# Two chained transformer blocks on one core: pooled groups 2 and 3 on VectorE, other waits of the first block, fillings moved

### What does this kernel compute?

```python
def first_block(...):
    ...
        mx, mc = hybrid_mixer(hx, hc, w_in[layer], ret_decay_logit[layer], ret_gn[layer], w_ret[layer],
                              win_sink[layer], w_win[layer], na_rpb[layer], w_na[layer], w_out[layer], need_ctx)
        x = x + mod_x[:, 2, None] * mx
        hx = modulate(rms_norm(x, g_ffn[layer]), mod_x[:, 3], mod_x[:, 4])
        x = x + mod_x[:, 5, None] * expert_choice_ffn(hx, w_router[layer], w_exp_gate[layer],
                                                      w_exp_up[layer], w_exp_down[layer])
    ...

POOL_WINDOWS = (2, 4, 8, 16)

def multiscale_pool(u):
    ...
    for g, w in enumerate(POOL_WINDOWS):
        lo = jnp.clip(t - w // 2, 0, L)
        hi = jnp.clip(t + w // 2, 0, L)
        cs = csum[..., g * POOL_GROUP:(g + 1) * POOL_GROUP]
        count = (hi - lo).astype(jnp.float32)[None, :, None]
        outs.append((jnp.take(cs, hi, axis=1) - jnp.take(cs, lo, axis=1)) / count)
    return (jnp.concatenate(outs, axis=-1) - uf).astype(u.dtype)

def pool_branch(zz, pool_w, pool_scale):
    B, L, _ = zz['pool_x'].shape
    pooled = multiscale_pool(zz['pool_x']).reshape(B, L, len(POOL_WINDOWS), POOL_GROUP)
    mixed = jnp.einsum('blgi,gio->blgo', pooled, pool_w).reshape(B, L, POOL_WIDTH)
    return mixed * pool_scale * jax.nn.silu(zz['pool_gate'])

def merge_branches(zz, y_mla, y_pool, y_gla, w_bm, w_bp, w_bg, w_out):
    gates = jax.nn.sigmoid(zz['merge'].astype(jnp.float32)).astype(y_mla.dtype)
    g_mla, g_pool, g_gla = jnp.split(gates, N_BRANCH, axis=-1)
    merged = g_mla * (y_mla @ w_bm) + g_pool * (y_pool @ w_bp) + g_gla * (y_gla @ w_bg)
    return merged @ w_out
```

### What was edited?

- **Retention statistics.** The sums of the four heads are taken one by one, with two eighths of the product of `k_w` after each, in a bank of their own.
- **Window attention.** Its tables are asked for before the end of the stage, once their place is free; a head waits only for its own rotation, and the values are waited for at their first use. The neighbourhood attention waits per head too.
- **Output products.** The second tile of `w_out` takes 3 of its 8 parts ahead instead of 6.
- **Pooling.** Groups 2 and 3 are computed on VectorE. GpSimd keeps groups 0 and 1, gives one low part ahead of each and waits for the table of counts after the first of them.
- **Fillings.** The 10, 7, 6, 4 and 4 fillings around the pooling and merge go. There are 5, 2, 2 and 2 new ones in the routing, 3 and 5 before and after the last experts, and in layer 1 there are 7 ahead of chunks 3, 4 and 5 instead of 8 ahead of chunks 3 and 5.
- **Decay product.** It uses all 128 rows, with zeros in the weights outside the 16 that count.

```diff
@@ -632,6 +632,28 @@
         pX = area(24704, 2 * (TOK + 32))
 
 
+        pS2 = (area(PB + 4 * TOK, TOK + 32), area(PB + 6 * TOK + 1600 + 3 * TOK, TOK + 32))
+
+        def pooling(engine, g, u, tmp, with_context, stepped):
+
+            a, w, lo = u, TOK + 32, 0
+            for n in range(g + 1):
+                o = tmp[(n + g) % 2]
+                s1 = 1 if n == 0 else 2 ** (n - 1)
+                s2 = 0 if n == 0 else 2 ** (n - 1)
+                new = lo + s1
+                stepped(engine.tensor_tensor(o[:, new:w - new], a[:, new - s1:w - new - s1],
+                                             a[:, new + s2:w - new + s2], ALU.add))
+                a, lo = o, new
+            segs = ([(8, 0, CTX)] if with_context else []) + [(280, CTX, SEQ)]
+            for x0, c0, n in segs:
+                ins = engine.tensor_tensor(pO[:, g, c0:c0 + n], a[:, x0:x0 + n], pCnt[:, g, c0:c0 + n], ALU.mult)
+            stepped(ins)
+            for x0, c0, n in segs:
+                ins = engine.tensor_tensor(pO[:, g, c0:c0 + n], pO[:, g, c0:c0 + n], u[:, x0:x0 + n],
+                                           ALU.subtract)
+            return ins
+
         def units(qts):
             return [(t, hh, qi) for t in range(4) for qi in range(len(qts)) for hh in range(2)]
 
...
@@ -977,15 +1006,16 @@
 
             def w_out(key, tiles, chunks):
                 both = []
+                ahead = (KT - 2, 3)
                 for f in range(2):
                     hi, lo = weight_parts(*tiles(f))
                     both.append((split(hi, a=KT), split(lo, a=KT), group("out", key, f)))
                     split_reader.append((psum_full, state["g"]))
-                    for k in range(KT - 2):
-                        out_products(*both[f], k, chunks, "merged_parts" if f == 0 else None)
+                    for k in range(ahead[f]):
+                        tile_products(*both[f], k, chunks, (mHi, mLo), "merged_parts" if f == 0 else None)
                 for f in range(2):
-                    for k in range(KT - 2, KT):
-                        ins = out_products(*both[f], k, chunks, "merged_parts" if f == 0 else None)
+                    for k in range(ahead[f], KT):
+                        ins = tile_products(*both[f], k, chunks, (mHi, mLo), "merged_parts" if f == 0 else None)
                     ins.then_inc(psum_full, 1)
                     done()
                 for f in range(2, KT):
...
@@ -1066,10 +1096,18 @@
                 ins = mm(ps[:, 0:SEQ], C("ones"), A3[:, h, :], True, True)
                 ins.then_inc(psum_full, 1)
             modulation_turn("mod1", 5)
-            pe.wait_ge(*E.next("head_squares", 4))
-            token_sums("ret", [rSq[:, h, :] for h in range(4)], range(4))
-
-            project_tile(("k_w", 0), ("k_w", 0), ALL)
+            hi, lo = weight_parts("k_w", 0)
+            ps, stat = group("k_w", 0), psum[:, 7 * 512:7 * 512 + 32]
+            for h in range(4):
+                pe.wait_ge(*E.next("head_squares"))
+                ins = columns_summed(stat, h, rSq[:, h, :], range(4))
+                if h == 3:
+                    ins.then_inc(sem("head_sums"), 1)
+                for k in (2 * h, 2 * h + 1):
+                    ins = tile_products(split(hi, a=KT), split(lo, a=KT), ps, k, ALL, (Hhi, Hlo))
+            ins.then_inc(psum_full, 1)
+            split_reader.append((psum_full, state["g"]))
+            done()
             pe.wait_ge(*E.next("rstd_ready"))
             for h in range(4):
                 spread(("ret", h), h * TT, range(4))
...
@@ -1102,10 +1140,12 @@
             ins.then_inc(sem("window_values"), 1)
             split_reader.append((sem("window_values"), 1))
             done()
-            pe.wait_ge(*E.next("rotated", 5))
             pe.wait_ge(*E.next("window_keys_padded"))
             pe.wait_ge(*E.next("second_keys_padded"))
-            pe.wait_ge(*E.taken("v_w"))
+            keys_rotated = E.seen.get("rotated", 0) + 1
+
+            def window_heads(t):
+                pe.wait_ge(*E.upto("rotated", keys_rotated + t + 1))
 
             def win_score(ps, t, hh, qi):
                 L, tiles = spans("win", qi)
...
@@ -1188,6 +1234,7 @@
 
             for tt in range(2):
                 hidden_turn(tt)
+                keep_warm(2)
             pe.wait_ge(*E.next("router_softmax"))
             ps = group("affT")
             for tt in range(4):
...
@@ -1317,6 +1365,8 @@
                 expert_product(tag, "exp_down", named, eHF, transposed)
                 if following is not None:
                     pe.wait_ge(*E.taken(tag, "XT"))
+
+            keep_warm(3)
 
             def first_ready(tt):
                 pe.wait_ge(*E.next("assigned"))
...
@@ -1350,6 +1400,7 @@
             state["tile"] += 48 * (turns - 1)
             state["ended"] = state["tile"]
             pair("last", PAIRS - 1, PAIRS - 1, None)
+            keep_warm(5)
             pe.wait_ge(*E.taken("last", "exp_down"))
             for q in range(4):
                 ps = group("comb", q)
...
@@ -1396,8 +1447,8 @@
                     for t in range(2):
                         ps = group("decay", l, d, t)
                         for ci, (c0, n) in enumerate(ALL):
-                            ins = mm(ps[:, ci * 512:ci * 512 + n], w2[32 * d:32 * d + 16, t * P:(t + 1) * P],
-                                     gSM[32 * d:32 * d + 16, c0:c0 + n], True, True)
+                            ins = mm(ps[:, ci * 512:ci * 512 + n],
+                                     w2[:, (2 * d + t) * P:(2 * d + t + 1) * P], gSM[:, c0:c0 + n], True, True)
                         ins.then_inc(psum_full, 1)
                 done()
 
...
@@ -1451,8 +1502,8 @@
                     pe.wait_ge(*E.taken("U", l, d, SCAN[d][-2]))
                 for c in OWN_CHUNKS[l]:
                     QI, QS, KS, QZ = gChunk(c % 2)
-                    if l == 1 and c % 2:
-                        keep_warm(8)
+                    if l == 1 and c > 2:
+                        keep_warm(7)
                     pe.wait_ge(*E.next("chunk_operands"))
                     ps = group("A", l, c)
                     for d in range(2):
...
@@ -1558,14 +1609,12 @@
                 if l == 0:
                     attention(("mlac", 0), mla_score(0, False), mla_value, attn_area(MW))
                 for g in range(4):
-                    if l == 1 and g >= 2:
-                        keep_warm(4)
                     project_tile((("px", l, g), 0), ("px", l, g), own)
                 def mixing():
 
                     w = split(weights("pool_w", l)[:, 0:512], a=4)
                     for g in range(4):
-                        pe.wait_ge(*E.next("pooled"))
+                        pe.wait_ge(*E.next("pooled" if g < 2 else "pooled_late"))
                         ps = group("mixed", l, g)
                         for ci, (c0, n) in enumerate(own):
                             ins = mm(ps[:, ci * 512:ci * 512 + n], w[:, g, :], pO[:, g, c0:c0 + n], True, True)
...
@@ -1573,7 +1622,7 @@
                     done()
                     pe.wait_ge(*E.next("branches_ready", 4))
 
-                merge(("l", l), own, [YM, YP, YG], (l,), mixing=mixing, waits=((0, 10), (7, 6))[l])
+                merge(("l", l), own, [YM, YP, YG], (l,), mixing=mixing)
                 if l == 0:
                     ps = group("rstd", "final")
                     for t in range(4):
...
@@ -1861,13 +1911,15 @@
             for t in range(4):
                 if t == 2:
                     modulation_rows(("mod2", 0), 1)
-                high()
+                if t < 3:
+                    high()
                 act.wait_ge(*E.written("k_n", t))
                 ps = cols("k_n", t)
                 act_(nK[:, t, 0:CTX], ps[:, 0:CTX], ACT.Copy)
                 act_(by_columns(nK[:, t, CTX:CTX + 448]), by_rows(ps[:, 512:1024])[:, :, 8:64], ACT.Copy)
                 act_(by_columns(nK[:, t, CTX + 448:TOK]), by_rows(ps[:, 512:1024])[:, :, 0:8], ACT.Copy)\
                     .then_inc(*E.read("k_n", t))
+            high()
             act.wait_ge(*E.next("dve_stage_done"))
             act.wait_ge(*E.next("pool_stage_done"))
             attention("na", attn_area(AT2), split(YC, a=4), 0)
...
@@ -2849,7 +2900,20 @@
                     dve.wait_ge(*E.taken("mixed", l, 3))
                     V.tensor_copy(tick[:, 5:6], YP[:, 3, TOK - 1:TOK]).then_inc(*E.sig("branches_ready", 4))
 
-                merge(("l", l), own, mixing)
+                def pooled(g):
+
+                    def stepped(ins):
+                        ins.then_inc(*E.sig("dve_step"))
+                        dve.wait_ge(*E.own())
+
+                    dve.wait_ge(*E.taken("px", l, g))
+                    u = pX[:, (g % 2) * (TOK + 32):(g % 2 + 1) * (TOK + 32)]
+                    pooling(V, g, u, pS2, l == 0, stepped).then_inc(*E.sig("pooled_late"))
+
+                dve.wait_ge(*E.next("counts_loaded", 16))
+                dve.wait_ge(*E.next("pads_zero"))
```

(102 more changed lines are left out.)

### What does the profiler show before the change?

One profiled execution on the slowest core, in us unless ns is written; L12 is line 12 of the kernel. 1 busy time (PEld: TensorE's weight loads), 2 busy tenths in 40 slices (PEclk: granted clock), 3 DMA queues, 4 the chain that ended last, 5 costly groups with the idle time before them and its releaser, 6 DMA issues.

```text
span 3008.5 us, 37694 instructions
## 1 busy us (share of the span) xinstructions
PE 2855.0 (95%) x15540; PEld 2133.5 (71%) x15540; DVE 993.3 (33%) x1431; ACT 898.6 (30%) x1364; POOL 645.0 (21%) x323
## 2 busy tenths in 40 slices
PE   6999999999989999999999999999998999999997
PEld 4856777788744433337899667999997888577886
DVE  3433421511252111113266543211134075643113
ACT  4222334522331111104333244211124333343223
POOL 1202012044410000001221002522222231006443
PEclk9999999999989999999999999999997999999999
DMA  6143113022369999993222002111133131003222
GB/s 251 70 193 151 44 51 118 16 97 98 140 248 417 422 422 422 422 421 129 79 81 81 30 1 92 57 70 57 62 107 126 56 107 65 29 8 123 89 97 98
DMA packets 64785, 424.73 MB, mean 141 GB/s; under 512 B 6848, under 2 KB 6848, under 8 KB 18176
## 3 DMA queue, kind: packets, MB, share of 16 engines
q1 hardware_dynamic: 52416, 375.41, 31.8%
q0 software_dynamic: 3808, 27.81, 2.4%
q10 hardware_dynamic: 8416, 19.40, 1.7%
HBM read 405.56 MB, written 17.04 MB: 140 GB/s over the span
## 4 chain that ended last, share of the span: by engine, by line
PE 80%; DMA 8%; DVE 4%; ACT 4%; issue 2%; POOL 1%; ACTq 0%; SPq 0%; DVEq 0%; POOLq 0%
PE psum L675 77%; DMA ring<-in_weights 5%; PE psum L678 3%; DMA late_slots<-in_weights 2%; ACT hidden_high L1682 1%; DMA residual<-in_acts 1%; DVE small L2220 1%; POOL weight_parts L2893 1%; ACT hidden L1676 0%; ACT arena L1691 0%; ACT arena L1713 0%; DMA arena<-in_t_count 0%; ACT weight_parts L1637 0%; ACT hidden L1675 0%; POOL arena L2987 0%
## 5 line engine op out<-in xcount | busy, mean ns | idle before, releaser
L675 PE MATMUL psum<-hidden_high,weight_parts 128*128 128x384 f32 (+2 forms) x3296 | 873.1, 365 | 28.5 <-DVE hidden_low L2171 12.8
L2893 POOL TENSOR_TENSOR weight_parts<-ring,weight_parts 128x1024 fp32r<-128x1024 f32 x218 | 537.8, 2468 | 1321.3 <-ACT weight_parts L1637 1301.1
L675 PEld LDWEIGHTS psum<-hidden_high,weight_parts 128*128 128x128 f32 x3296 | 607.5, 191 | 108.0 <-issue 21.9
L675 PE MATMUL psum<-hidden_low,weight_parts 128*128 128x384 f32 (+2 forms) x2160 | 653.7, 363 | 6.2 <-issue 4.6
L1637 ACT ACTIVATE weight_parts<-ring 128x1024 fp32r<-128x1024 f32 x218 | 230.5, 1059 | 1088.9 <-PE psum L675 1062.0
L675 PE MATMUL psum<-arena 128*64 128x128 f32 (+8 forms) x3120 | 496.8, 364 | 19.2 <-DMA arena<-in_weights 6.5
L675 PEld LDWEIGHTS psum<-hidden_low,weight_parts 128*128 128x128 f32 x2160 | 402.5, 190 | 46.9 <-issue 6.4
L675 PEld LDWEIGHTS psum<-arena 128*64 128x64 f32 (+3 forms) x3120 | 278.1, 159 | 179.6 <-issue 141.8
L1691 ACT ACTIVATE arena<-psum 128x512 f32<-128x512 f32 (+4 forms) x224 | 159.9, 720 | 394.6 <-PE psum L675 378.2
L2300 DVE TENSOR_TENSOR arena<-arena,psum 128x512 f32<-128x512 f32 (+1 forms) x72 | 55.9, 777 | 516.7 <-PE psum L675 515.9
L675 PE MATMUL psum<-ring,arena 128*64 128x512 f32 (+1 forms) x792 | 193.4, 600 | 14.9 <-DMA ring<-in_weights 13.2
(11 more groups left out here) (288 smaller groups left out, 2545.1 us busy)
## 6 DMA issues: line engine op xcount, KB each, us to landing
ring<-in_weights SPq DMA_DIRECT2D x260, 1024.0 KB, 6.7
late_slots<-in_weights SPq DMA_DIRECT2D x48, 1024.0 KB, 15.0
arena<-in_weights SPq DMA_DIRECT2D x48, 1024.0 KB, 17.2
spilled_projections<-arena ACTq DMA_DIRECT2D x14, 384.0 KB, 2.3
arena<-spilled_projections ACTq DMA_DIRECT2D x3, 1536.0 KB, 12.4
residual<-in_acts POOLq DMA_DIRECT2D x1, 3072.0 KB, 19.9
arena<-in_bias POOLq DMA_DIRECT2D x1, 3072.0 KB, 10.3
arena<-in_t_count POOLq DMA_DIRECT2D x2, 1536.0 KB, 11.0
```

Source lines behind the costliest of these rows:

```text
L675: return nc.tensor.matmul(o, lhsT, rhs, start=start, stop=stop)
L2893: G_.tensor_tensor(parts[:, i % 2, 1, :], tile_at(t), parts[:, i % 2, 0, :], ALU.subtract).then_inc(*E.sig("tile_split"))
```

### How long did it take before?

| | before |
|---|---|
| median of three runs | 3011.75 us (3006.28 to 3014.37) |
| profiled execution, its own time | 3010.27 us |
| its span | 3008.5 us |
| TensorE matmul busy | 2855.0 us, 95% |
| VectorE busy | 993.3 us, 33% |
| ScalarE busy | 898.6 us, 30% |
| GpSimd busy | 645.0 us, 21% |
| mean granted TensorE clock | 0.974 |

### What was predicted before the run?

TensorE was taken to bound the kernel almost everywhere, its matmuls busy 95% of the span. Terms of 17 + 5 + 8 + 1 = 31 us were taken as 28, so 3011.75 becomes 2984 us, with 2971 to 3000 holding 8 times in 10.

### Faster or slower?

New time over old: 0.9861, so faster.

The median fell from 3011.59 us to 2970.51 us (2964.17 to 2971.20, four runs): ratio 0.9861, interval 0.9842 to 0.9880. That is 41.1 us, against the 28 us forecast. The profiled execution is the quickest of the four, so the two traces differ by 46.1 us of span.

The account below looks back on a forecast made before the run.

Parts of the forecast that it names:

- the term of the first block: First block: products among the head sums, earlier tables and waits per head should take back 8 us.
- The output tiles: Product of `w_out`: its change was counted as nothing.
- Grouped head sums: First block, 238 to 262 us: clock 0.79 there was read as 5 us lost.
- Decay product counted as nothing: Decay product: its change was given no gain in the sum.
- Pooling and merge: Pooling of both layers: two groups on VectorE and needless fillings gone, with shorter waits in layer 1, together 17 us.
- Chunk 4: Layer 1: seven fillings ahead cost 3.3 us, spare the wait and about 5 us of half clock; 5 us net.
- Routing and experts: Weights come at DMA's pace in the routing; fillings there and around the last experts bring 1 us net.
- The other side: VectorE late, TensorE waits some 10 us per layer at the mixing, then half clock: 3022 us; slower had chance 0.03.

### Why was the prediction wrong?

**The main cause.** Most of what the forecast missed lies in the first block: the sums of the four retention heads taken one by one among products, window tables asked for earlier, and attentions that wait per head. With all of these put back the changed kernel took 2987.3 us instead of 2970.5, so they are worth 16.8 us of the 41.1 (18.5 us in the traces). The forecast gave 8 us for them. It added up 31 us, took 28 and named 2984 us, and its range ended at 2971, half a microsecond above the measured time.

**The step that failed.** It is the term of the first block. The forecast added two losses that it read in the trace before, 5 us of half clock from 238 to 262 us and 4.9 us of idleness from 306 to 330 us, and took 8 of these 9.9. The traces show three more. The window tables arrived late and TensorE idled 3.3 us at the first rotation; put back alone, this made the stretch up to the window values 5.1 us longer. The neighbourhood attention had the same start as the window attention, with every head and all values waited for, 3.2 us of it for one ScalarE copy; putting both starts back made that stretch 4.0 us longer. And half clock came with the idle start: the last products of the window values and the first scores took 19.34 us at clock 0.82 with the waits back, 15.27 us at 1.00 without. The mechanism was right, and the term was mis-sized: it was counted at two places where it acts at four. The waits per head are not all of it: with both starts put back ScalarE also had 1.06 us of a weight part ahead of its copy and a table load of 1.28 us ahead of the first exponential, both in the chain of waits, and the two shares were not separated. The output tiles, also counted as nothing, share in what is left of that stretch, some 1.2 us: with the starts put back it was 302.3 us, and 303.5 before.

**Grouped head sums: right.** The forecast read 5 us of half clock around the sums of the retention heads. With only these sums taken together again the stretch was 34.08 us at clock 0.90 instead of 30.06 us at 1.00, and the kernel 4.5 us slower.

**Decay product counted as nothing: wrong.** With 16 rows back the kernel took 2973.7 us, 3.2 us more, and layer 0's stretch was 123.83 us instead of 120.82. The clock fell within the product and behind it: 0.94 over the 56 us from it on, against 1.00 with 128 rows. On 16 rows TensorE also waits 0.64 us within the product, so the rows alone are not shown to be the cause.

**Pooling and merge: right in kind, too high by 3.5 us.** 17 us were forecast for two pooled groups on VectorE and no fillings; the two stretches gave 6.7 us in layer 0 and 6.8 us in layer 1. Layer 0 gave more than the 4.7 us of its fillings: from the first pooled input to the mixing 89.49 us became 83.71, and 83.69 to 83.71 in five more kernels with this pooling. Layer 1 gave less than the 12.3 us of the forecast, which let 2.4 us of waiting for a low part and most of 3.1 us of issue go and gave 2 us back for the first gate's low part. After the change TensorE waited 4.8 us for that low part and 2.3 us for issue. The low part still stands behind pooled group 1 on GpSimd, and group 0 behind the transfer of the counts. GpSimd's timeline after the change:

```profile
2676.13 1.52 POOL L645 TENSOR_TENSOR arena<-arena 128x798 f32<-128x798 f32 x1 [2.31 <-DMA arena<-in_t_count]
2677.72 1.29 POOL L650 TENSOR_TENSOR arena<-arena 128x512 f32<-128x512 f32 x1
...
2683.11 3.88 POOL L645 TENSOR_TENSOR arena<-arena 128x798 f32<-128x798 f32 x2
...
2690.62 6.16 POOL L2957 TENSOR_TENSOR weight_parts<-ring,weight_parts 128x1024 fp32r<-128x1024 f32 x2
```

ScalarE's high part of that gate starts at 2690.69 us, released by the end of group 1, so GpSimd's order is not the only thing that holds it (another order was not tried). With all four groups on GpSimd and no fillings the kernel took 2981.9 us, 11.4 us more: the fillings of before were no cost that could simply be struck, they stood in waits that VectorE's share removed. Subtracting them at 0.465 us each was right only together with the move. What the change would take with the fillings kept was not tried.

The Trainium skill's GPSIMD Engine Reference, section 4.1, sends elementwise additions to VectorE and calls GpSimd about twice as slow with two inputs. Here, with the other engine idle, a product of 512 elements took 1.29 us on GpSimd and 0.69 us on VectorE, 1.9 times as long and in agreement; an addition of 798 elements took 1.52 and 0.98 us, 1.6 times as long, so somewhat less. How much of the gain is VectorE's speed and how much the second queue of work was not separated.

**Chunk 4: right.** Seven fillings ahead of chunk 4 of layer 1 were to spare a wait of 3.19 us and the half clock behind it, 5 us net. From the products of chunk 3 to the sums behind the chunks it was 4.9 us.

**Routing and experts: not shown.** One microsecond was forecast for 19 new fillings. Between the same pieces of work 604.22 us became 603.58, but the six kernels of the experiments, four with all of these fillings and two with all but 5, took 603.24 to 605.90 us there, so no gain stands out of the scatter.

**The other side.** It was feared that VectorE would come late with groups 2 and 3. In layer 1 it finished them at 2708 us, and after two products of the first gate it sat idle for 11.0 us ahead of the first mixed product, which TensorE had yet to make.

### What carries over to other kernels?

Where TensorE bounds a kernel, price each wait at the clock that follows it too: find every place where a stage begins by waiting for all of its inputs, and let it wait for the first head and the first use. See what the engine that it waits for does just ahead, too: a table load or other work in front of the copy lies in the same wait. Look for the same start elsewhere before you sum up. Fillings are to be counted as cost only after the wait they stand in is gone; a work list that moves to a second engine can be worth more than its instructions, as other engines wait for what stood behind it.

### What did the runs show of the hardware?

- **The same code, another clock.** At the first row of the chains above, a point that no edit of any kernel reaches, the traces stand at 210.74 us (after) to 216.79 us (head sums together). In the first 60 us the granted clock was 0.97 in the first of these and 0.82 in the second. The four spans of the changed kernel were 2962.4 to 2969.4 us. The stretches of the first block repeat within 0.1 us in kernels that have the same code there (the first is 86.45, 86.42, 86.44 and 86.44 us in four of them), so parts of a few microseconds are better read there. This does not hold everywhere: layer 0's chunks with the latent attention, unchanged, took 294.79 to 299.20 us.
- **Few rows, lower clock.** With four products on 16 rows, 16 records, and a wait of 0.64 us within them the clock of the stretch from there on was 0.94; the same on 128 rows, without the wait, kept 1.00.
- **VectorE and GpSimd slow each other.** In layer 1 after the change the low part took 2.39 us alone and 3.08 us on average (6.16 us for two) beside VectorE, whose additions took 2.36 us each (7.09 us for three) beside GpSimd and 0.98 us alone. The fourth addition of the last group started 0.25 us behind a low part and took 3.06 us:

```profile
2687.47 7.09 DVE L645 TENSOR_TENSOR arena<-arena 128x798 f32<-128x798 f32 x3
...
2700.39 0.98 DVE L645 TENSOR_TENSOR arena<-arena 128x798 f32<-128x798 f32 x1
...
2703.20 2.47 POOL L2957 TENSOR_TENSOR weight_parts<-ring,weight_parts 128x1024 fp32r<-128x1024 f32 x1 [6.42 <-ACT weight_parts L1686]
...
2703.45 3.06 DVE L645 TENSOR_TENSOR arena<-arena 128x784 f32<-128x784 f32 x1
```

The Trainium skill's page SBUF — State Buffer, section on the two separate sides, says that an operation of VectorE with two SBUF inputs and one of GpSimd take a shared pair of ports by an exclusive lock, and that the later one blocks. The trace agrees: of the pair just shown the later one, on VectorE, took 2.1 us longer than alone, and the earlier one 0.1 us.
